# Reordering the expert gathers: down rows first, 31 up rows at the end, eleven of them summed by VectorE

### What is the reference?

```
idx, gate = 16 best of 128 x 128 experts, for each of 8 heads of each token
u   = expert_down[idx]                       # rows of 2048 float32
a   = einsum('td,thkd->thk', h, u)           # "dots"
act = gelu(a) * gate
out = einsum('thk,thkd->td', act, expert_up[idx])
x   = x + gate2 * out
```

### Which lines change?

The order of gathers has 12 down rows, then 13 times two or three up rows and four down rows, then the 31 up rows that are left. Eleven up rows (41, 43, ... 61, in place of 55, 57, 59, 61) are added by VectorE, and they land in the slots of the last eleven down rows. The up ring of 8 slots holds only the rows of TensorE. There are nine sets of diagonals in place of three; the copy of the gate stays where it was.

```diff
-LEAD = 3
-GATHERS = [("down", n) for n in range(PER * LEAD)]
-for _g in range(PICK_GROUPS):
-    GATHERS += [("up", PER * _g + n) for n in range(PER)]
-    if _g + LEAD < PICK_GROUPS:
-        GATHERS += [("down", PER * (_g + LEAD) + n) for n in range(PER)]
+FIRST_DOWN = 3 * PER
+GATE_AFTER = 3
+GATHERS, _ups = [("down", n) for n in range(FIRST_DOWN)], 0
+for _g in range(FIRST_DOWN // PER, PICK_GROUPS):
+    _more = 3 if _g % 2 else 2
+    GATHERS += [("up", n) for n in range(_ups, _ups + _more)]
+    GATHERS += [("down", PER * _g + n) for n in range(PER)]
+    _ups += _more
+GATHERS += [("up", n) for n in range(_ups, PICKS)]
...
-BY_VECTOR = [55, 57, 59, 61]
+BY_VECTOR = list(range(PICKS - 1 - 2 * DOWN_RING, PICKS - 1, 2))
...
+def up_slot(n):
+    return (tensor_done(n) - 1) % UP_RING, (tensor_done(n) - 1) // UP_RING
+def down_slot(n):
+    last = PICKS - DOWN_RING + BY_VECTOR.index(n)
+    return last % DOWN_RING, last
...
-        DIAGS = 3
+        DIAGS = len(diag_at)
...
                     else:
-                        s = n % UP_RING
                         if n % PER == 0:
                             pool.wait_ge(ups_chosen, n // PER + 1)
-                        if n >= UP_RING and n - UP_RING in BY_VECTOR:
-                            pool.wait_ge(sums_done, vector_done(n - UP_RING))
-                        elif n >= UP_RING:
-                            pool.wait_ge(ups_done, tensor_done(n - UP_RING))
+                        if n in BY_VECTOR:
+                            s, last = down_slot(n)
+                            pool.wait_ge(dots_done, last + 1)
+                            row, landed = down_row[s], down_landed[s]
                         else:
-                            pool.wait_ge(tile_used, N_TILES - UP_RING + n + 1)
+                            s, turn = up_slot(n)
+                            if turn:
+                                pool.wait_ge(ups_done, tensor_done(n) - UP_RING)
+                            else:
+                                pool.wait_ge(tile_used, N_TILES - UP_RING + n + 1)
+                            row, landed = up_row[s], up_landed[s]
...
                 for i, n in enumerate(BY_VECTOR):
-                    s = n % UP_RING
-                    dve.wait_ge(up_landed[s], 16 * (n // UP_RING + 1))
+                    s, last = down_slot(n)
+                    dve.wait_ge(down_landed[s], 16 * (last // DOWN_RING + 2))
```

More of the change, by code:

```diff
@@ L108, in tensor_done @@
     return sum(m <= n for m in BY_TENSOR)
-def vector_done(n):
-    return sum(m <= n for m in BY_VECTOR)
+def up_slot(n):
[3 more added lines that the diff above has]
+    return last % DOWN_RING, last
 FINAL = [(0, 0, BANK), (1, 0, BANK // 2), (1, BANK // 2, BANK)]
@@ L219, in build @@
         home_last = at("home_last", [P, D], o + 42 * KB)
-        DIAGS = 3
-        diag = [at(f"diag{d}", [P, PER, T], o + (38 + d) * KB) for d in range(DIAGS)]
+        tail = o + 51 * KB + 512 + RING * 8 * KB
+        diag_at = [o + k * KB for k in (38, 39, 40, 50)] + [tail + k * KB for k in range(5)]
+        DIAGS = len(diag_at)
+        diag = [at(f"diag{d}", [P, PER, T], diag_at[d]) for d in range(DIAGS)]
         o += 51 * KB + 512
@@ L360, in _ @@
                     else:
-                        s = n % UP_RING
                         if n % PER == 0:
                             pool.wait_ge(ups_chosen, n // PER + 1)
-                        if n >= UP_RING and n - UP_RING in BY_VECTOR:
-                            pool.wait_ge(sums_done, vector_done(n - UP_RING))
-                        elif n >= UP_RING:
-                            pool.wait_ge(ups_done, tensor_done(n - UP_RING))
-                        else:
-                            pool.wait_ge(tile_used, N_TILES - UP_RING + n + 1)
+                        if n in BY_VECTOR:
+                            s, last = down_slot(n)
+                            pool.wait_ge(dots_done, last + 1)
+                            row, landed = down_row[s], down_landed[s]
+                        else:
+                            s, turn = up_slot(n)
[4 more added lines that the diff above has]
+                            row, landed = up_row[s], up_landed[s]
                         pool.indirect_dma_start(
-                            up_row[s][:, :], None, up,
+                            row[:, :], None, up,
                             bass.IndirectOffsetOnAxis(ap=up_rows[:, n:n + 1], axis=0),
-                            bounds_check=N_EXPERTS - 1, oob_is_err=False).then_inc(up_landed[s], 16)
+                            bounds_check=N_EXPERTS - 1, oob_is_err=False).then_inc(landed, 16)
             @block.tensor
@@ L660, in _ @@
                         pe.wait_ge(diag_ready, n + PER)
-                    pe.wait_ge(up_landed[s], 16 * (n // UP_RING + 1))
+                    pe.wait_ge(up_landed[s], 16 * (turn + 1))
                     last = n == BY_TENSOR[-1]
@@ L793, in _ @@
                                        scale=acts[:, PER * k + n:PER * k + n + 1]).then_inc(diag_ready, 1)
-                    if k == DIAGS:
+                    if k == GATE_AFTER:
                         for g in range(2):
@@ L1051, in _ @@
                 for i, n in enumerate(BY_VECTOR):
-                    s = n % UP_RING
+                    s, last = down_slot(n)
                     into = vector_sum if n == BY_VECTOR[-1] else h2_rows
-                    dve.wait_ge(up_landed[s], 16 * (n // UP_RING + 1))
+                    dve.wait_ge(down_landed[s], 16 * (last // DOWN_RING + 2))
                     if i == 0:
-                        dve.tensor_scalar(into[:, :], up_row[s][:, :], acts[:, n:n + 1], None, ALU.mult)\
+                        dve.tensor_scalar(into[:, :], down_row[s][:, :], acts[:, n:n + 1], None, ALU.mult)\
                            .then_inc(sums_done, 1)
@@ L1059, in _ @@
                         dve.wait_ge(sums_done, i)
-                        dve.scalar_tensor_tensor(out=into[:, :], in0=up_row[s][:, :], scalar=acts[:, n:n + 1],
+                        dve.scalar_tensor_tensor(out=into[:, :], in0=down_row[s][:, :], scalar=acts[:, n:n + 1],
                                                  in1=h2_rows[:, :], op0=ALU.mult, op1=ALU.add)\
```

### Where does the old version spend its time?

How to read it: one execution, slowest core, us unless ns; L and a number is a source line. 1 busy time by engine, 2 the same in 40 slices (tenths; PEclk the granted TensorE clock), 3 DMA queues, 4 the chain that set the end, 5 groups by cost and what they waited for, 6 DMA issues and landing times.

```text
span 846.9 us, 5768 instructions; the slowest of 8 cores (832.2 to 846.9 us)
## 1 busy us (share of the span) xinstructions
PE 583.4 (69%) x2328; PEld 197.9 (23%) x2328; DVE 229.9 (27%) x409; ACT 62.1 (7%) x155; POOL 127.0 (15%) x132
## 2 busy tenths in 40 slices
PE   3858676997867657676657776677665548577766
PEld 0212232343412211121112221222211112222222
DVE  1000010121000000000010000126838666777886
ACT  0200010021000000010000000101001101101100
POOL 0000000000000000000000000001325554656631
PEclk9898799999999898999988999999886876888989
DMA  9999999999999999999999999999999998999983
GB/s 271 326 333 332 339 341 338 339 338 341 340 341 341 341 344 339 340 341 341 336 345 341 335 346 344 338 340 333 342 340 338 331 329 290 328 320 296 333 286 108
DMA packets 33450, 276.50 MB, mean 326 GB/s; under 512 B 11746, under 2 KB 12002, under 8 KB 12266
## 3 DMA queue, kind: packets, MB, share of 16 engines
q1 hardware_dynamic: 14992, 207.63, 72.5%
q0 software_dynamic: 18432, 68.51, 24.1%
HBM read 341.32 MB, written 0.52 MB: 404 GB/s over the span
## 4 chain that ended last, share of the span: by engine, by line
DMA 79%; PE 15%; issue 3%; DVE 2%; SPq 0%; POOL 0%; ACT 0%; POOLq 0%; DVEq 0%
DMA slot_pair<-stream 59%; PE bank L387 8%; DMA slot_pair<-up,up_rows 8%; DMA home_keys<-down,expert 6%; DMA home_xn<-down,expert 4%; PE bank L648 3%; PE bank L462 3%; DMA home_query<-down,expert 3%; DVE products_b L1044 1%; PE h_rows L637 0%; SPq L319 0%; DVE x L1069 0%; DVE gate L1068 0%; PE h_rows L579 0%; POOL home_keys L356 0%
## 5 line engine op out<-in xcount | busy, mean ns | idle before, releaser
L387 PE MATMUL bank<-slot_pair,cond_rep 128*64 128x512 f32 x768 | 210.3, 697 | 106.8 <-DMA slot_pair<-stream 106.7
L648 PE MATMUL bank<-slot_pair,diag 128*64 128x512 f32 x480 | 130.3, 703 | 70.3 <-DMA slot_pair<-up,up_rows 70.1
L387 PE MATMUL bank<-slot_pair,h_t 128*64 128x512 f32 x448 | 111.5, 645 | 43.3 <-DMA slot_pair<-stream 42.2
L387 PEld LDWEIGHTS bank<-slot_pair,cond_rep 128*64 128x64 f32 x768 | 59.1, 157 | 249.9 <-issue 129.8
L356 POOL DMA_INDIRECT home_xr<-down,expert x6 | 6.1, 1012 | 587.2 <-DVE expert L1018 584.9
L648 PEld LDWEIGHTS bank<-slot_pair,diag 128*64 128x64 f32 x480 | 43.8, 161 | 156.8 <-issue 155.1
L370 POOL DMA_INDIRECT slot_pair<-up,up_rows x64 | 63.2, 988 | 90.8 <-PE bank L648 55.7
L387 PEld LDWEIGHTS bank<-slot_pair,h_t 128*64 128x64 f32 x448 | 33.5, 147 | 116.7 <-issue 66.4
L827 DVE TENSOR_TENSOR small<-h_rows,vec 128x8 f32<-128x8 f32 x8 | 1.0, 165 | 173.7 <-PE h_rows L406 173.7
L387 PE MATMUL bank<-slot_pair,m_t 128*64 128x512 f32 x128 | 32.6, 657 | 16.4 <-DMA slot_pair<-stream 16.4
L462 PE MATMUL bank<-slot_pair,h_t 128*128 128x512 f32 x64 | 27.8, 594 | 0.3 <-DMA slot_pair<-stream 0.3
(11 more groups left out here) (179 smaller groups left out, 354.1 us busy)
## 6 DMA issues: line engine op xcount, KB each, us to landing
slot_pair<-stream SPq DMA_DIRECT2D x97, 2048.0 KB, 33.6
xr<-x_rows SPq DMA_DIRECT2D x1, 1024.0 KB, 15.2
pool_wt<-pool_w SPq DMA_DIRECT2D x1, 1024.0 KB, 36.4
keys<-keys_t SPq DMA_DIRECT2D x1, 1024.0 KB, 35.7
slot_pair<-up,up_rows POOLq DMA_INDIRECT x64, 19.2
vec<-vec_in SPq DMA_DIRECT2D x1, 488.5 KB, 5.6
slot_pair<-down,expert POOLq DMA_INDIRECT x22, 23.7
out<-x SPq DMA_DIRECT2D x1, 256.0 KB, 2.1
```

The lines of the kernel that those rows point to most:

```text
L387: mm = pe.matmul(bank[b][h * T:(h + 1) * T, :], lhs(cc), w[:, c, h, :], start=(cc == 0 and not opened), stop=(cc == 2 * count - 1))
L648: mm = pe.matmul(bank[g][h * T:(h + 1) * T, :], lhs, rows[:, h * BANK:(h + 1) * BANK], start=first, stop=last)
```

### How fast was the old version?

| what | value |
|---|---|
| time, median of 3 runs | 844.48 us (842.71 to 845.03) |
| the profiled execution, its own time | 848.68 us |
| its span on the slowest core (7) | 846.9 us (cores: 832.2 to 846.9) |
| PE busy | 583.4 us (69%) |
| DVE busy | 229.9 us (27%) |
| POOL busy | 127.0 us (15%) |
| chain that ended last | DMA 79%, PE 15%, issue 3%, DVE 2% |

### What was predicted before the run?

The gathers were taken to bound the kernel; of 18.1 us unused DMA time about 8.5 could be won, and perhaps 2 from earlier holes: 844.5 - 10.5 = 834 us, 8 times in 10 between 827 and 842.

### Did it help?

New time over old: 1.0043, so close to no change.

The changed kernel takes 847.16 us (median of 17 runs), the kernel before beside it 844.59 us (17 runs): a ratio of 1.0043, with a 95% interval of 1.0024 to 1.0061. The profiled execution took 847.36 us; its slowest core is core 3 with a span of 845.5 us (before: core 7 with 846.9 us, core 3 with 840.3 us).

What follows compares the result with a forecast made beforehand.

Steps and rivals of the forecast that it cites:

- The gathers bound the kernel up to about 810 us: Before the tail: DMA engines busy about all the time up to 810 us, at 344 GB/s in the last full stretch.
- the DMA engines ran dry in the tail: In the tail of the kernel before: shares of 0.72, 0.61 and 0.33 leave 18.1 us of DMA time unused.
- bring the dots forward: At the end: the downs end some 50 us before the transfers do, so the dots are off the end.
- The step that failed: Last 31 up rows: 50 us of DMA, with TensorE's 20 rows (45 us) and VectorE's eleven (26 us) side by side.
- All gathers were taken to be of one size: Every gather moves 0.54 MB in 1.6 us; four down rows with 2.5 up rows take 10.4 us of DMA.
- The queue was to stay full to the end: Tail: with 19 slots in place of 8 for the last 31 up rows, the queue should stay full to the end.
- the forecast gain: Whole kernel: about 8.5 us of the unused DMA time and perhaps 2 from earlier holes, 10.5 us in all.
- The rival named in the forecast: Tail: TensorE's clock stays low, the last 20 rows cost 3.7 us each, 74 us, ending near 852 us; slower 0.07.

### Why was the prediction wrong?

The forecast was 834 us (827 to 842), 10.5 us faster; measured were 2.6 us slower.

**What was right.** The gathers bound the kernel up to about 810 us, the DMA engines ran dry in the tail of the kernel before, and moving the down rows ahead does bring the dots forward: the last dot ends 20.6 us earlier in the mean of the eight cores.

**The step that failed: that behind the down rows the transfers would still be the longest, with TensorE at their side.** The forecast gave the last 31 up rows 50 us of DMA, and 45 us of TensorE running beside them, and so let the tail end with the queue. Both halves of it were off.

- All gathers were taken to be of one size, 0.54 MB or 1.6 us. In the trace after the change the gather of an up row is 0.40 MB and that of a down row 0.67 MB. At the same rate (0.54 MB in 1.6 us) the 31 up rows, 12.3 MB, are 37 us of DMA and not 50, and a group of four down rows with 2.5 up rows, 3.7 MB, is 11.0 us and not 10.4. The heavy rows went ahead and the light ones were left for the end, so the tail is shorter on the DMA engines than the work that hangs on it.
- TensorE's rows could not start beside the transfers from the last down issue on. On the slowest core the first of them was issued at 776.6 us and landed at 798.5, behind the down rows still in the queue, 4.5 us ahead of the last dot's end. From there on its 20 rows and the vector sum took 38.1 us, less than the 45 us forecast for the rows (a row took 1.8 us and not 2.3), but no longer hidden by 50 us of transfers.
- The queue was to stay full to the end, and did not. On the slowest core the DMA engines lost 23.9 us from 780 us on (the kernel before: 18.3 us on its slowest core). GpSimd stood still for 4.3 and 6.5 us until TensorE had freed slots, and from 801 us on it issued one gather in 1.26 us; 0.40 MB in 1.26 us are some 317 GB/s, less than the 344 GB/s of the last full stretch of the kernel before. Its last issue came at 824.6 us in the mean of the cores, as in the kernel before (824.1 us).

**The main cause of the measured outcome** is TensorE's work on the up rows that were moved behind the dots. From 798.5 us on, TensorE of the slowest core is busy for 38.1 us of the 42.5 us to 841.1 us: 20 rows and the vector sum. Then come 4.4 us of gate, add and store. Before the change 8 such rows stood behind the last down rows, so 12 rows, 21 us at 1.8 us each, moved out of a stretch in which TensorE had time to spare. The traces show it as that: in the mean of the eight cores TensorE's busy time behind the last dot grew from 13.2 to 34.4 us, 21.2 of the 22.6 us by which this part grew, and its waits there by only 1.4 us (2.7 to 4.1). The 22.6 us are a little more than the 20.6 us by which the dots came forward.

That TensorE's work sets the end is read from the traces of further runs. With four rows for VectorE in place of eleven, so that TensorE adds 27 of the 31 rows, the ratio to the kernel before rose from 1.0043 to 1.0094, some 4 us, and TensorE was busy for 44.9 of the 45.3 us between the last dot and its own end (means of the eight cores). With nine of VectorE's eleven adds left out the ratio was 1.0015, with VectorE's rows mixed into the gathers of the tail 0.9994, with both 1.0013. So about 4 us were won at most, and TensorE was still busy for 36.6 of 39.8, 35.8 of 37.8 and 33.4 of 36.0 us of that stretch. With the adds left out, and with the gathers mixed, TensorE of the slowest core ran 19 rows without a gap, but there the granted clock was 0.81 and a row took 2.1 to 2.2 us, so these two cores alone prove little. A direct test, half of the matmuls of each tail row left out, missed its aim: a row took 1.90 us as before, and the time stayed (1.0009). That a faster TensorE alone would bring the forecast gain was therefore not shown.

On the changed kernel itself TensorE waits for 4.4 us behind 798.5 us on the slowest core. There the chain of waits runs through GpSimd's issues from 801 to 829 us, the last landing but one at 835.7 us and TensorE's last rows; the eleven adds end close by, at 836.9 us. No run made the issues faster by themselves. As long as the first row of the tail lands when it does, 4.4 us is all that this core could gain from it, since the other 38.1 us are TensorE's own.

**The rival named in the forecast** had the right engine and the wrong reason: it feared 3.7 us per row at a low clock. The granted clock was 1.00 between 800 and 830 us, the higher of the two levels, with TensorE at work without long gaps from 798.5 us on, and a row took 1.8 us. The number of rows did it.

**What both orders lose.** With the fetched rows spread evenly over the DMA engines the old order took 830.3 us and the new one 833.3 us; with the same totals spread unevenly (9, 8 or 7 rows of each pick to an engine) 838.5 and 844.3 us. Uneven engines cost 8 to 11 us, but in either order, and evenness does not turn the comparison round.

### What carries over to other kernels?

Work that overlaps with transfers is free only while transfers are left: whoever reorders a queue should add up, for each engine, the work that is left from the last landing of the rows moved ahead, here 20 rows of 1.8 us on TensorE in place of 8. Take the bytes of each kind of gather apart before dividing a stretch by their mean. And before an engine's time is tested by leaving out instructions, read in the trace whether those instructions ran one after the other at all.

### What did the runs show of the hardware?

- Two matmuls that write to partitions 0 to 63 and 64 to 127 run at the same time: with one of each pair left out a single row took 1.90 us (four records) in place of 1.94 us (eight). The Trainium skill (page "TensorEngine Tiling (Array Packing)", section "Key Properties") says that different tiles can load weights and multiply in parallel; the trace agrees.
- With nine adds left out, cores 2 and 3 had a granted clock of 0.81 from 807 to 840 us, with TensorE busy for all of it, and 19 rows took 40.1 to 41.5 us; core 0 had 1.00 from 807 to 827 us, with 19.70 of 20 us busy, and core 1 0.91. The value lies between the two levels. The Trainium skill (page "TensorE: Matmul & The Clock Gate", section "Seeing it yourself") tells of a third ratio, 13/16, that takes the whole die. The trace agrees in the value, but here only two of the four cores of the die had it throughout. With TensorE adding 27 rows, all eight cores had 1.00 from 807 to 840 us, six of them busy for all of it; the cause is open.
- A gather in which rows are left out loads the DMA engines by the partitions that are left in: with the same totals, one row in eight more on four engines cost 8.2 and 11.0 us.
